# Plain float32 products, without hi and lo parts, for the queries, z, the gates and the branch outputs of a hybrid encoder layer

**Profiler page.** How to read it: one execution, slowest core, us unless ns; L and a number is a source line. 1 busy time by engine, 2 the same in 40 slices (tenths; PEclk the granted TensorE clock), 3 DMA queues, 4 the chain that set the end, 5 groups by cost and what they waited for, 6 DMA issues and landing times.

```text
span 651.2 us, 14800 instructions; the slowest of 8 cores (638.7 to 651.2 us)
## 1 busy us (share of the span) xinstructions
PE 585.8 (90%) x6248; PEld 421.9 (65%) x6248; DVE 402.2 (62%) x671; ACT 274.2 (42%) x487; POOL 212.8 (33%) x228
## 2 busy tenths in 40 slices
PE   0599999399999999999999999999987797889897
PEld 0499999386667777776767766666664454455454
DVE  2748967603564454334662468556585788999992
ACT  3627646604341321343232153323433357667760
POOL 0130003423370270367154046012012274854340
PEclk9789999759999999999999999999997897998788
DMA  8732123002221211411120116447395696988720
GB/s 230 260 132 97 68 95 130 32 2 99 92 93 46 66 42 59 108 41 63 63 67 16 33 56 193 131 130 223 130 296 145 211 315 212 331 277 290 237 83 16
DMA packets 23574, 84.85 MB, mean 130 GB/s; under 512 B 2617, under 2 KB 3537, under 8 KB 23381
## 3 DMA queue, kind: packets, MB, share of 16 engines
q1 hardware_dynamic: 23509, 83.92, 39.8%
HBM read 83.63 MB, written 0.27 MB: 129 GB/s over the span
## 4 chain that ended last, share of the span: by engine, by line
PE 70%; DVE 15%; issue 6%; ACT 6%; DMA 2%; SPq 0%; POOL 0%; DVEq 0%; ACTq 0%; POOLq 0%
PE g_bank L835 17%; PE g_bank L811 10%; PE d_bank L767 8%; PE d_bank L899 6%; PE d_bank L910 6%; PE g_bank L822 4%; DVE w_lo L1468 3%; PE d_bank L912 3%; PE d_bank L774 2%; DMA cst<-in_consts 2%; PE d_bank L883 2%; DVE w_lo_late L1468 1%; ACT w_hi L1210 1%; PE d_bank L932 1%; DVE w_lo_more L1468 1%
## 5 line engine op out<-in xcount | busy, mean ns | idle before, releaser
L1468 DVE TENSOR_TENSOR w_lo<-raw,w_hi 128x1024 fp32r<-128x1024 f32 x55 | 76.0, 1382 | 60.0 <-ACT w_hi L1210 60.0
L1210 ACT CAST w_hi<-raw 128x1024 fp32r<-128x1024 f32 x55 | 57.3, 1043 | 64.5 <-PE g_bank L835 38.6
L767 PE MATMUL d_bank<-hown_hi 128*66 128x512 f32 x197 | 83.1, 437 | 0.9 <-DVE S L1785 0.6
L1995 POOL TENSOR_TENSOR nm<-nn,cst 128x256 f32<-128x256 f32 x72 | 53.0, 737 | 78.6 <-PE d_bank L899 40.0
L1751 DVE TENSOR_TENSOR yx<-yx,d_bank 128x512 f32<-128x512 f32 (+1 forms) x60 | 37.5, 631 | 47.6 <-PE d_bank L912 43.9
L910 PEld LDWEIGHTS d_bank<-yx,wx 64*64 64x64 f32 x960 | 50.5, 133 | 21.3 <-issue 21.3
L910 PE MATMUL d_bank<-yx,wx 64*64 64x64 f32 x960 | 60.0, 226 | 0.0
L912 PE MATMUL d_bank<-wx,yx 64*64 64x64 f32 x768 | 49.5, 218 | 0.0
L899 PEld LDWEIGHTS d_bank<-yx,nm 64*64 64x64 f32 x960 | 32.7, 134 | 20.4 <-issue 17.8
L1417 ACT COPY wx<-d_bank 128x256 f32<-128x256 f32 x60 | 22.1, 371 | 54.5 <-PE d_bank L899 54.3
L912 PEld LDWEIGHTS d_bank<-wx,yx 64*64 64x64 f32 x768 | 44.2, 135 | 0.0
(11 more groups left out here) (419 smaller groups left out, 1459.0 us busy)
## 6 DMA issues: line engine op xcount, KB each, us to landing
raw<-in_stream SPq DMA_DIRECT2D x77, 512.0 KB, 3.9
raw_more<-in_stream SPq DMA_DIRECT2D x27, 512.0 KB, 4.7
raw_late<-in_stream SPq DMA_DIRECT2D x25, 512.0 KB, 5.5
raw_chain<-in_stream SPq DMA_DIRECT2D x15, 512.0 KB, 6.1
xt<-in_xs SPq DMA_DIRECT2D x5, 512.0 KB, 10.0
cst<-in_consts SPq DMA_DIRECT2D x1, 1776.5 KB, 19.4
mx<-in_mem SPq DMA_DIRECT2D x1, 1024.0 KB, 6.0
bias<-bias_rows SPq DMA_DIRECT2D x1, 664.1 KB
```

The lines of the kernel that those rows point to most:

```text
L767: mm(bank[0:T, :], hown_hi[:, 0, 0:T], hown_hi[:, 0:8, 0:64], start=True, stop=True)
L1210: copy(hi_of(u), raw_of(u)).then_inc(hi_made, 1)
L1468: v.tensor_tensor(lo_of(u), raw_of(u), hi_of(u).bitcast(F), ALU.subtract).then_inc(lo_made, 1)
L1995: say(g_.tensor_tensor(nm[:, b, l % 2], nn[:, b], four(pair_mask(l)), ALU.mult), nm_made)
```

**Old kernel.**

| what | value |
|---|---|
| median of two runs | 657.0 us |
| the profiled execution | 653.02 us, span of its slowest core 651.2 us |
| busy in the span: PE, DVE, ACT, POOL | 585.8, 402.2, 274.2, 212.8 us |
| 100 to 150 us: PE busy, granted clock | 39.67 us, 0.73 |
| 150 to 300 us: PE busy, granted clock | 49.20 + 49.74 + 49.74 us, 1.00 |
| 300 to 450 us: PE busy, granted clock | 49.51 + 48.88 + 49.85 us, 1.00 |
| 450 to 500 us: PE, DVE busy, granted clock | 44.36, 34.68 us, 0.93 |
| 500 to 550 us: PE, DVE busy, granted clock | 40.30, 36.55 us, 0.86 |
| 550 to 600 us: PE, DVE busy, granted clock | 44.00, 49.65 us, 0.92 |
| w_hi on ACT (L1210, raw to w_hi) | 55 times, 1043 ns each, 57.3 us |
| w_lo on DVE (L1468, raw and w_hi to w_lo) | 55 times, 1382 ns each, 76.0 us |

**Task.**

```python
h = rmsnorm(x, norm_mix_g[l])
aq, ak, av, dq, dk, dv, dz, db, da, mq, gates = _split(h @ w_in[l], IN_SPLITS)
y_attn = windowed_gqa(...)            # from aq, ak, av
y_dn = deltanet_branch(dq, dk, dv, dz, db, da, ...)
y_mem = memory_cross_attention(mq, rmsnorm(mem, mem_norm_g[l]), ...)
g_attn, g_dn, g_mem = jnp.split(jax.nn.sigmoid(gates), N_BRANCH, axis=-1)
merged = (g_attn * (y_attn @ w_br_attn[l]) + g_dn * (y_dn @ w_br_dn[l])
          + g_mem * (y_mem @ w_br_mem[l]))
x = x + merged @ w_out[l]
h = rmsnorm(x, norm_ffn_g[l])
u = dwconv_centred(h @ ffn_w_up[l], ffn_conv_w[l]) + ffn_conv_b[l]
u_gate, u_val = jnp.split(u, 2, axis=-1)
x = x + (jax.nn.silu(u_gate) * u_val) @ ffn_w_down[l]
```

**Modification.** The units of the queries (aq), the memory queries (mq), z, the gates and the branch outputs (by) are multiplied in plain float32, straight from the raw tile: one matmul per 128 rows in place of three. The list product_units gives 4 + 4 + 4 + 24 + 12 = 48 such units of two steps of 128 rows each. They have no w_hi and w_lo and take no place in the ring of split tiles; the other units follow each other in that ring, and a unit is split only at a place in the list where it is expected to be loaded (LOADED_AT). The activations hown and y_ are kept as single float32 tiles; hown is made by GpSimd as the sum of hi and lo parts, and the low parts y_lo, with the copies that made y_hi, are gone. hown_hi stays for the extra matmuls.

```diff
+WHOLE_KINDS = ("aq", "mq", "z", "gate", "by")
...
+WHOLE = {U_FIRST[key] + i for key in U_FIRST if key[0] in WHOLE_KINDS for i in range(len(product_units(key)))}
...
-HI_PLACE = ring_places(HI_N, *((since, n) for since, n in zip(HI_SINCE, HI_MORE) if n))
+HI_PLACE = ring_places(HI_N, *((since, n) for since, n in zip(HI_SINCE, HI_MORE) if n), units=[u for u in range(len(UNITS)) if u not in WHOLE])
...
+    SPLIT_AT = max(SPLIT_AT, LOADED_AT[NUMBER])
     SPLITS[SPLIT_AT].append(NUMBER)
...
+                if kind in WHOLE_KINDS:
+                    slot, _, nth = RAW_PLACE[u]
+                    pe.wait_ge(raw_loaded[slot], 16 * nth)
+                    w = by_rows(raw_of(u), u)
+                    for k in range(nk * part_ // parts, nk * (part_ + 1) // parts):
+                        kt = k0 + k
+                        src = y_[:, key[1], kt, :] if kind == "by" else hown[:, kt, HALO:HALO + T]
+                        last = mm(banks[0][0:T, :], src, w[:, k, :], start=first and kt == 0, stop=final and k == nk - 1)
+                    if final:
+                        last.then_inc(g_full, 1)
+                    elif part_ == parts - 1:
+                        last.then_inc(unit_used, 1)
+                    return
...
-                elif kind == "oT":
-                    act.wait_ge(o_gated, 1)
-                    copy(y_hi[:, 2], yd[:]).then_inc(part_hi, 1)
...
-                        ins = v.scalar_tensor_tensor(yd[at], src[:, :, h, :], param("do"), zT[at], ALU.mult, ALU.mult)
-                    ins.then_inc(o_gated, 1)
-                    dve.wait_ge(o_gated, 1)
-                    free(low_part(y_lo[:, 2], yd[:], y_hi[:, 2], HI_AT[st]), f)
+                        ins = v.scalar_tensor_tensor(y_[:, 2][at], src[:, :, h, :], param("do"), zT[at], ALU.mult, ALU.mult)
+                    free(ins, f)
...
-                    say(g_.tensor_copy(hown_lo[:], hT_lo[:, :, 0:OWN_COLS]), hown_made)
+                    say(g_.tensor_tensor(hown[:], hT_hi[:, :, 0:OWN_COLS].bitcast(F), hT_lo[:, :, 0:OWN_COLS].bitcast(F), ALU.add), hown_made)
```

More of the change, by code:

```diff
@@ L348, in units_before, with ring_places @@
     return sum(ends_unit(o) for o in ORDER[:ORDER.index(step)])
-def ring_places(n, *more):
-    queue, out, places_ = [(i, None, 0) for i in range(n)], [], n
-    for u in range(len(UNITS)):
+def ring_places(n, *more, units=range(len(UNITS))):
+    queue, out, places_ = [(i, None, 0) for i in range(n)], {}, n
+    for u in units:
         for since, added in more:
@@ L359, in ring_places @@
         slot, before, nth = queue.pop(0)
-        out.append((slot, before, nth + 1))
+        out[u] = (slot, before, nth + 1)
         queue.append((slot, u, nth + 1))
     return out
+WHOLE = {U_FIRST[key] + i for key in U_FIRST if key[0] in WHOLE_KINDS for i in range(len(product_units(key)))}
 AREAS_FREE = (max((("attn_o", 1), ("mout",)), key=ORDER.index), ("chain", OTHERS - 1), ("uw", 1, 1))
@@ L369 @@
 RAW_PLACE = ring_places(RAW_N, *zip(RAW_SINCE, RAW_MORE))
-HI_PLACE = ring_places(HI_N, *((since, n) for since, n in zip(HI_SINCE, HI_MORE) if n))
+HI_PLACE = ring_places(HI_N, *((since, n) for since, n in zip(HI_SINCE, HI_MORE) if n), units=[u for u in range(len(UNITS)) if u not in WHOLE])
 UP0 = U_FIRST[("up", 0)]
 BY_POOL = {U_FIRST[("wout", 0)] + u for u in POOL_TAIL} | set(range(UP0 + POOL_FROM, len(UNITS) - POOL_END, POOL_EVERY))
-SPLIT_NTH = [sum((w in BY_POOL) == (u in BY_POOL) for w in range(u)) + 1 for u in range(len(UNITS))]
+SPLIT_NTH = [sum((w in BY_POOL) == (u in BY_POOL) for w in range(u) if w not in WHOLE) + 1 for u in range(len(UNITS))]
+LOADED_AT, LOAD_AT = [], -1
+for NUMBER, (_, BEFORE, _) in RAW_PLACE.items():
+    if BEFORE is not None:
+        LOAD_AT = max(LOAD_AT, LAST_USE[BEFORE])
+    for SINCE, AREA in zip(RAW_SINCE, AREAS_FREE):
+        if NUMBER == SINCE:
+            LOAD_AT = max(LOAD_AT, ORDER.index(AREA))
+    LOADED_AT.append(LOAD_AT if LOAD_AT < 0 else min([USE for USE in LAST_USE[:NUMBER - 1] if USE > LOAD_AT][1:2] or [LOAD_AT]))
 SPLITS = {PLACE: [] for PLACE in range(-1, len(ORDER))}
@@ L381 @@
 FIRST_SPLITS = [ORDER.index(("x", t)) for t in (2, 3, 4)]
-for NUMBER, (_, BEFORE, _) in enumerate(HI_PLACE):
+for NUMBER, (_, BEFORE, _) in HI_PLACE.items():
     if NUMBER < len(FIRST_SPLITS):
@@ L427, in encoder_layer @@
         hown_hi = after("hown_hi", [P, KT, OWN_COLS], R)
-        hown_lo = after("hown_lo", [P, KT, OWN_COLS], R)
+        hown = after("hown", [P, KT, OWN_COLS])
         merged0 = at_end[0]
@@ L521, in encoder_layer @@
         room_end = at_end[0]
-        y_hi = after("y_hi", [P, 3, 4, T], R)
-        y_lo = after("y_lo", [P, 3, 4, T], R)
+        y_ = after("y_", [P, 3, 4, T])
         zT = after("zT", [P, 4, T])
-        yd = after("yd", [P, 4, T])
         tg = after("tg", [T, 2, 512])
@@ L591, in encoder_layer @@
         b_made, em_made, nm_made, kk_made, egl_made, state_made = (signal(n) for n in ("b_made", "em_made", "nm_made", "kk_made", "egl_made", "state_made"))
-        vn_made, o_added, o_scaled, o_gated, m_summed, m_merged, x2_scaled, x2_rooted = (signal(n) for n in (
-            "vn_made", "o_added", "o_scaled", "o_gated", "m_summed", "m_merged", "x2_scaled", "x2_rooted"))
+        vn_made, o_added, o_scaled, m_summed, m_merged, x2_scaled, x2_rooted = (signal(n) for n in (
+            "vn_made", "o_added", "o_scaled", "m_summed", "m_merged", "x2_scaled", "x2_rooted"))
         ua_made, conv_made, silu_made, glu_made, fhi_made, f_split, edges_zero, pads_zero, out_made = (signal(n) for n in (
@@ L606, in encoder_layer @@
                 hi_count += 2
-            elif st[0] in ("attn_o", "mout", "oT", "mgT", "h2T"):
+            elif st[0] in ("mgT", "h2T"):
                 HI_AT[st] = hi_count
@@ L823, in product_piece @@
                             continue
[L824 to L828, removed]
+                        if kind == "wout":
                             rows, src = T, (m_hi, m_lo)[part][:, kt, :]
@@ L1392, in _ @@
                     g = a[0]
-                    copy(y_hi[:, 0, 2 * g:2 * g + 2, :], filled(f)[:, 0:2 * T].rearrange("p (i q) -> p i q", i=2)).then_inc(part_hi, 1)
+                    free(copy(y_[:, 0, 2 * g:2 * g + 2, :], filled(f)[:, 0:2 * T].rearrange("p (i q) -> p i q", i=2)), f)
                 elif kind == "mkT":
@@ L1410, in _ @@
                 elif kind == "mout":
-                    copy(y_hi[:, 1], filled(f)[:, 0:4 * T].rearrange("p (c q) -> p c q", q=T)).then_inc(part_hi, 1)
+                    free(copy(y_[:, 1], filled(f)[:, 0:4 * T].rearrange("p (c q) -> p c q", q=T)), f)
                 elif kind == "decs":
@@ L1709, in _ @@
                     ins.then_inc(attn_scaled, 1)
[L1710 to L1713, removed]
                 elif kind == "mscore":
@@ L1726, in _ @@
                     ins.then_inc(mem_scaled, 1)
-                elif kind == "mout":
-                    free(low_part(y_lo[:, 1], filled(f)[:, 0:4 * T].rearrange("p (c q) -> p c q", q=T), y_hi[:, 1], HI_AT[st]), f)
                 elif kind == "dec":
```

**Outcome.** The edit cost 1.5% of the run time.

The kernel after takes 664.2 us (median of 11 runs, 660.42 to 666.22) beside 655.0 us before (median of 10). The ratio of the two is 1.0147, with a 95% interval of 1.0118 to 1.0175: slower by one and a half per cent. The profiled execution took 665.83 us, its slowest core 663.8 us.

The account below looks back on a forecast made before the run. The prediction took TensorE to be the limit in the recurrence, about 130 to 500 us. Its terms summed as 657 + 20 (plain products) - 4 (earlier start) - 8 (behind the recurrence) - 8 (quicker engines) = 657 us, range 645 to 669.

Parts of the forecast that it names:

- the ring of split tiles is then free for w_out and the first of ffn_w_up, so these are split earlier: Between 495 and 540 us, behind the recurrence: y_lo gone and following weights split earlier, about 8 us less.
- 20 us for the plain products: All 96 steps: plain float32 0.91 us against 0.70 us split, 0.21 us more each, +20 us, some 18 in the recurrence.
- 8 us for engines that answer sooner: In the recurrence: ScalarE and VectorE, rid of 48 splits each, shorten hidden waits of TensorE; 8 us less, least certain.
- 4 us ahead of the recurrence: At 119 us, before the gates: VectorE's 3.96 us of splits that the recurrence waits for go, 4 us less.
- The rival: Recurrence bound by TensorE's own work, nothing hidden; feed-forward transition gains only y_lo: 671 us; slower by over 2%, chance 0.13.

**Why the prediction was wrong.**

**The outcome and its main cause.** No change was forecast (657 us, range 645 to 669); the kernel took 664.2 us, 1.47% more than before, inside the range and clear of noise on the slow side. The main cause of that 1.47% is the ring of split weight tiles, which fell from 8 to 3: the places where its five extra tiles are handed out, units 45 and 64, are units that the change no longer splits, and the test is for equality. With the five tiles handed out again, and the splits of w_out from its fourth unit on kept behind the recurrence, the kernel with plain products takes 1.0017 times the time before (0.999 to 1.0043). The tiles alone give only part of it, 1.0099 (1.0061 to 1.0136): the free tiles draw the splits of w_out ahead of the recurrence's last steps, and TensorE waits 2.5 and 2.0 us for the VectorE operations behind them. The smaller ring put into the old kernel, with no plain product, takes 1.0102 times (1.0073 to 1.013). What the plain products cost and what the missing splits give are about equal; the plain products with all splits still made take 1.0198 times (1.0173 to 1.0223).

**The step that failed: "the ring of split tiles is then free for w_out and the first of ffn_w_up, so these are split earlier", 8 us less.** Between the last state update and w_out 5.2 us were gained (26.4 to 21.2 us, median of the cores). Of those, 1.9 us come with the plain products alone, where y_lo and its copies are gone but every unit is still split (24.5 us); the other 3.3 us when the splits go too. But the ring was not free, it was short: w_out to ffn_w_up took 1.9 us more. The forecast had no term at all for what followed, 2.8 us in ffn_w_up and 7.0 us in w_down, where TensorE now waits for GpSimd's 3.9 us splits. The old kernel with three tiles shows the same: w_down 45.5 us against 39.5. This could be read ahead of any run from the diff and the list of units: a loop over fewer units, and an equality with a unit's number.

**The step that was too large: 20 us for the plain products.** Only the size was off. It rested on 0.21 us for each of 96 steps, 18 us in the recurrence. With every split kept, the recurrence grew by 11.5 us over 75 steps, 0.15 us each. The plain matmul of 512 columns was estimated at 0.91 us, and the timelines of one step bear that out (three old matmuls 0.76 us, and 0.15 us more after). The old step was priced too low, at 0.70 us: its first matmul holds TensorE for 0.28 us after matmuls of another shape, so the step is 0.76 us. And 18 us at 0.21 us are 86 steps, where 75 stand in the recurrence.

**The step that was too large the other way: 8 us for engines that answer sooner.** With plain products the recurrence takes 341.5 us when every unit is still split and 340.0 us without those splits, 1.5 us. That a matmul starts 0.33 us after one of 0.235 us had been read as a wait; it is no wait for these engines: in the kernels with plain products the median from such an extra matmul to the recurrence's next is 0.38 us, with the splits and without them (core 3, 160 to 460 us). TensorE's own work sets the pace there, so taking 52 us of work from VectorE and 39 us from ScalarE within the recurrence moved it hardly at all. That this error and the last one cancelled there was luck: 18 - 8 = 10 us was forecast, and 10.0 us measured.

**The step that held: 4 us ahead of the recurrence.** In the traces of the kernel before and after, the median start differs by only 0.8 us, and the clock differs too: from 90 to 110 us four cores of the trace before had the full clock and none after. The traces of six kernels (before, after and the four variants measured), core by core, show the step. Among cores below the full clock in those 20 us, the recurrence starts at a median of 153.5 us where the 48 units are split (18 cores) and 150.4 us where they are not (17 cores); among cores at the full clock at 149.0 us (6 cores) and 142.4 us (7 cores). That is 3 to 7 us earlier. The runs do not show why some cores kept the full clock there.

**The rival.** It named 671 us, if nothing were hidden in the recurrence and only y_lo gained behind it. Its condition was true in the recurrence, and its size too large for the reason above; it had no term for the ring either.

**What the table of stretches leaves open.** Its medians add up to 15.7 us (10.0 + 1.9 + 2.8 + 7.0 - 5.2 - 0.8), while the timed medians differ by 9.2. The first stretch is the term that one trace shows badly. Over the executions on record the span of the median core grew from 647.9 us (20 executions) to 659.2 (12), by 11.3 us; with the 16.5 us behind the start this leaves an estimate of 5 us for the first stretch, within the 3 to 7 above. The rest is that the time is that of the slowest core: in the trace before, that core had a granted clock of 0.79 from 610 to 650 us and took 43.0 us for w_down, against a median of 39.5.

**What to carry to other kernels.**

When a change takes items out of a numbered stream, check every place that compares with a number of that stream: a buffer ring that silently stays small leaves the result as it was and turns up only as new waits. Relief for engines that are not the limit is worth little: 1.5 us in the recurrence for some 90 us of work. Leaving splits out was worth 3 to 7 us ahead of it, where two of them had stood in the chain with 3.96 us. Where an engine gets free buffers, its work starts earlier, and it must not stand in the queue ahead of the chain, or beside VectorE on GpSimd.

**What the runs showed of the hardware.**

A plain float32 matmul with 512 columns leaves two records and costs about 0.91 us of TensorE's time at full clock (a step of 1.24 us less the 0.33 us of its extra matmul), where three float32r matmuls for the same rows cost 0.76 us behind matmuls of another shape. The Trainium skill, FP8 and Floating Point Precision, section TensorE Precision Notes, says that true float32 takes four passes through the array. The two records do not show passes, but the direction agrees: the plain product is 0.91 / 0.76 = 1.2 times as long as the three.

Some small VectorE operations grow several times over while GpSimd splits a unit, even one on 128x8 elements: TENSOR_SCALAR 0.17 to 1.74 us, o_nat 0.76 to 3.20 us for two, vn from nm and vn 0.43 to 2.11 us, S 0.48 to 2.63 us for two. Others do not: the operation just ahead of that vn, which reads a PSUM bank (d_bank) and one SBUF tile, took 0.41 us beside the same subtraction on GpSimd. The old y_lo looks like such a case: 2.26 us for 128x264 elements in the trace before, while GpSimd was splitting a unit from 496.04 to 500.20 us. The Trainium skill, GPSIMD Engine Reference, section Specifications, says that GpSimd shares its SBUF interfaces with VectorE and contends with VectorE's instructions in a 2-port mode or with two SBUF inputs; the slow operations with two SBUF inputs (vn, S, o_nat), and the fast one with a single SBUF input, agree with that. Which mode the TENSOR_SCALAR ran in, no trace here shows.
